# A causal mask added to the attention scores by one matmul per head instead of one per group of heads

**Trace summary.** One profiled execution on the slowest core, in us unless ns is written; L12 is line 12 of the kernel. 1 busy time (PEld: TensorE's weight loads), 2 busy tenths in 40 slices (PEclk: granted clock), 3 DMA queues, 4 the chain that ended last, 5 costly groups with the idle time before them and its releaser, 6 DMA issues.

```text
span 1027.5 us, 14728 instructions
## 1 busy us (share of the span) xinstructions
PE 964.7 (94%) x5536; PEld 816.0 (79%) x5536; DVE 659.4 (64%) x820; ACT 469.6 (46%) x700; POOL 52.9 (5%) x58
## 2 busy tenths in 40 slices
PE   4888999889999999999889999998999989999996
PEld 1566877679999987877679999996786779999995
DVE  3767798887455476656876455558545876554565
ACT  1254554545454444534344454443644725544440
POOL 2021110100000001000020000001000010000000
PEclk9999999999999999999999999999999999999998
DMA  9959766848646675511457655653543347456531
GB/s 289 285 151 306 200 210 219 303 149 284 203 165 191 207 256 110 192 62 51 134 149 241 205 172 180 202 190 117 171 144 99 116 156 263 166 188 207 178 123 42
DMA packets 105624, 186.93 MB, mean 182 GB/s; under 512 B 8433, under 2 KB 58625, under 8 KB 105553
## 3 DMA queue, kind: packets, MB, share of 16 engines
q1 hardware_dynamic: 100160, 176.28, 53.7%
q0 software_dynamic: 2592, 8.53, 2.9%
q10 hardware_dynamic: 2818, 1.40, 0.5%
HBM read 185.13 MB, written 1.05 MB: 181 GB/s over the span
## 4 chain that ended last, share of the span: by engine, by line
PE 76%; DVE 11%; issue 4%; ACT 4%; POOL 2%; DMA 1%; POOLq 0%; ACTq 0%; DVEq 0%
PE PJ L1723 13%; PE PJ L1724 13%; PE PJ L1725 13%; PE AT L1865 8%; PE AT L1864 8%; PE AT L1863 8%; DVE wlo L1041 2%; POOL rstd L444 2%; DVE acc L1062 1%; PE AT L1949 1%; PE AT L1714 1%; DMA raw<-in_w_out_dram 1%; ACT whi L557 1%; DVE bn L1123 1%; DVE x L1136 1%
## 5 line engine op out<-in xcount | busy, mean ns | idle before, releaser
L1041 DVE TENSOR_TENSOR wlo<-raw,whi 128x1024 fp32r<-128x1024 f32 x144 | 172.7, 1221 | 49.7 <-ACT whi L557 49.1
L1863 PE MATMUL AT<-hT_hi,whi 128*128 128x256 f32 x720 | 203.8, 283 | 0.0
L1865 PE MATMUL AT<-hT_hi,wlo 128*128 128x256 f32 x720 | 203.8, 283 | 0.0
L1864 PE MATMUL AT<-hT_lo,whi 128*128 128x256 f32 x720 | 203.7, 283 | 0.0
L1166 DVE TENSOR_TENSOR wlo<-raw,whi 128x1024 fp32r<-128x1024 f32 x144 | 169.9, 1222 | 32.2 <-ACT whi L615 31.4
L557 ACT ACTIVATE whi<-raw 128x1024 fp32r<-128x1024 f32 x144 | 146.3, 1054 | 58.1 <-DMA raw<-in_w_in_dram 36.1
L1723 PE MATMUL PJ<-whi,uhi 128*128 128x512 f32 x432 | 171.0, 396 | 1.7 <-DVE wlo L1041 0.9
L1724 PE MATMUL PJ<-wlo,uhi 128*128 128x512 f32 x432 | 169.1, 391 | 0.0
L1725 PE MATMUL PJ<-whi,ulo 128*128 128x512 f32 x432 | 168.7, 391 | 0.0
L615 ACT ACTIVATE whi<-raw 128x1024 fp32r<-128x1024 f32 x144 | 144.4, 1049 | 46.5 <-PE PJ L1725 43.9
L1723 PE MATMUL PJ<-whi,hT_hi 128*128 128x512 f32 (+1 forms) x336 | 139.5, 415 | 10.0 <-DVE hT_lo L1080 3.9
(11 more groups left out here) (291 smaller groups left out, 1024.7 us busy)
## 6 DMA issues: line engine op xcount, KB each, us to landing
raw<-in_mlp_w_dram SPq DMA_DIRECT2D x128, 512.0 KB, 4.7
raw<-in_w_ada_dram SPq DMA_DIRECT2D x48, 512.0 KB, 6.1
raw<-in_w_in_dram SPq DMA_DIRECT2D x32, 512.0 KB, 6.5
raw<-in_w_mlp_in_dram SPq DMA_DIRECT2D x32, 512.0 KB, 5.0
raw<-in_w_mlp_out_dram SPq DMA_DIRECT2D x32, 512.0 KB, 5.2
raw<-in_c_w_in_dram SPq DMA_DIRECT2D x24, 512.0 KB, 4.5
raw<-in_a_w_in_dram SPq DMA_DIRECT2D x12, 512.0 KB, 5.1
raw<-in_w_out_dram SPq DMA_DIRECT2D x8, 512.0 KB, 5.6
```

Source lines behind the costliest of these rows:

```text
L1041: tt(wlo[:, n % SPL, :], raw_slot(r), whi[:, n % SPL, :].bitcast(F32), ALU.subtract).then_inc(raw_done, 1)
L1863: mm(o, whi[:, s % SPL, c], hT_hi[:, k, :], start=first, stop=False, skip_group_check=True)
L1864: mm(o, whi[:, s % SPL, c], hT_lo[:, k, :], start=False, stop=False, skip_group_check=True)
L1865: ins = mm(o, wlo[:, s % SPL, c], hT_hi[:, k, :], start=False, stop=last, skip_group_check=True)
```

**Timings so far.**

| what | value |
|---|---|
| time, median of 3 runs | 1029.26 us (1026.39 to 1031.94) |
| the profiled execution's own time | 1029.26 us |
| its span in the trace | 1027.5 us |
| TensorE matmuls busy | 964.7 us, 94%, 5536 instructions |
| TensorE weight loads busy | 816.0 us, 79%, 5536 instructions |
| VectorE busy | 659.4 us, 64% |
| ScalarE busy | 469.6 us, 46% |
| mean DMA rate | 182 GB/s |
| mean granted TensorE clock | 0.985 of full speed |

**Computes.**

```python
for blk in range(s // Q_BLOCK):
    s0, s1 = blk * Q_BLOCK, (blk + 1) * Q_BLOCK
    logits = jnp.einsum('bhqd,bhkd->bhqk', qh[:, :, s0:s1], kh[:, :, :s1]).astype(jnp.float32) * scale
    logits = logits + cum[:, :, s0:s1, None] - cum[:, :, None, :s1]
    logits = jnp.where(q_pos >= k_pos, logits, -jnp.inf)
    p = jax.nn.softmax(logits, axis=-1).astype(v.dtype)
    outs.append(jnp.einsum('bhqk,bhkd->bhqd', p, vh[:, :, :s1]))
```

**Change tried.** The one mask matmul of a group goes. Each head's score product now starts its own accumulation, and a mask matmul of 128 columns, with the identity as weights, follows it and adds to the last 128 keys of that head. The group's semaphore `at_mm` is set by the last mask matmul instead of the last score matmul.

```diff
--- before.py
+++ after.py
@@ -1938,15 +1938,13 @@
                 if before:
                     pe.wait_ge(at_exp, before[-1] + 1)
                 kw = P * (t + 1)
-                n_heads = len(heads)
-                mm(AT[:, S_BANK[n], :].rearrange("p (u k) -> p u k", u=n_heads)[:, :, kw - P:kw], identb[:, :],
-                   negb[:, :].unsqueeze(1).broadcast_to([P, n_heads, P]), start=True, stop=False, skip_group_check=True)
                 for u, h in enumerate(heads):
                     rows = slice(0, 104) if fox else slice(0, 64)
                     q = qT[rows, h * S + t * P:h * S + (t + 1) * P]
                     k0 = h * S if fox else (1024, 1536)[br] + S * (h // 4)
                     o = AT[:, S_BANK[n], u * kw:(u + 1) * kw]
-                    ins = mm(o, q, kT[rows, k0:k0 + kw], start=False, stop=True, skip_group_check=True)
+                    mm(o, q, kT[rows, k0:k0 + kw], start=True, stop=False)
+                    ins = mm(o[:, kw - P:kw], identb[:, :], negb[:, :], start=False, stop=True)
                 ins.then_inc(at_mm, 1)
```

**Forecast.** The prediction took TensorE to bound the kernel: 30 added changes at about 0.045 us of exposed weight load, nothing for columns and nothing given back, made +1.4 us on 1029.3, so 1030.7 us, range 1026.5 to 1034.5.

**Effect.** The kernel now needs 0.91% more time.

| | before | after |
|---|---|---|
| time, median | 1028.79 us (1026.03 to 1031.94, 6 runs) | 1037.83 us (1036.09 to 1038.51, 6 runs) |
| ratio, with its 95% interval | | 1.0091 (1.0067 to 1.0114) |
| span of the profiled execution | 1027.5 us | 1038.4 us |
| its own time | 1029.26 us | 1040.25 us |
| its mean granted clock | 0.985 | 0.981 |

The kernel became slower by 9.0 us, 0.9%, outside the range of the prediction. The profiled execution of after is one of the longer ones (1040.25 us), so its trace shows 10.9 us of difference in the span, not 9.0.

The account below looks back on a forecast made before the run.

Parts of the forecast that it names:

- What bounds the kernel: Whole kernel: TensorE bounds it, on the chain of waits for 76% of the span; additions to its stream count nearly in full.
- No columns are added, and the order of mask and scores costs nothing: Mask matmuls: 6144 columns before and afterwards, so columns change nothing; DVE's maximum waits for the group's last matmul in either order.
- The price of an added mask: Score groups: the next head's f32 load, behind a 0.055 us mask, exposes about 0.045 us per added change, 1.4 us in all.
- The slow case: All 48 masks: neither load overlaps, 9.8 us against 2.6 us now, about 1036.5 us; slower by over 0.5% given 0.09.

**Why the prediction was wrong.**

**The main cause.** The change makes TensorE alternate, within the score groups of the second block, between products over 64 rows and mask matmuls over 128 rows: 40 more steps between the two forms, each about 0.12 us, 5 us in all, and more time at the half clock besides, 3.4 us. With the mask matmul cut to 64 rows in the second block (which leaves out the mask of queries 64 to 127), and every added matmul and load kept, the kernel took 1030.24 us instead of 1037.83 us, a ratio to the kernel before of 1.0000; a head with 128 keys went from 0.58 us back to 0.33 us. With the score products widened to 104 rows instead (which adds 40 foreign rows to the scores) it took 1027.03 us. At such a step the next weight load doesn't run ahead: in the second block the mask's load and its matmul both start at 478.91 us, while in the fox groups, whose products have 104 rows, the load starts 0.11 us ahead (88.17 and 88.28), and so it does with the mask of 64 rows (473.32 and 473.43). The page "TensorEngine Tiling (Array Packing)" of the Trainium skill, section "Tiling Modes", says: "Mode switching requires drain". The trace agrees in that a step has a price, (2.80 - 2.05) / 6 = 0.125 us in a group of four heads; that the 64-row products count as another mode, and that a drain is what takes this time, isn't shown by a run.

**The sum of the 9.0 us.** By the timelines, a group of four heads in the second block costs 0.92 us more (1.88 to 2.80), four times. A group of two, measured from its transposes to the second projection matmul behind it, went from 2.09 to 2.35 us, 0.26 us more, eight times. That is 5.8 us. The time lost to the granted clock grew by 3.4 us on average. Together they are 9.2 us, and the times differ by 9.0. The fox groups add 0.9 us by their timelines (2 x 0.21 + 4 x 0.11), which with per-head masks there alone didn't show in the times (1029.55 us against 1029.62). The executions give the same split without a timeline: time x mean granted clock, which leaves out what the lower clock costs, went from 1013.8 to 1019.3 us, 5.5 us, of which 40 steps at 0.125 us are 5.0. With the steps gone and the masks kept it was 1014.0 us.

**What bounds the kernel: right.** The prediction said that TensorE does and that what is added to its stream counts nearly in full. TensorE's busy time grew by 10.8 us and the span of the profiled execution by 10.9 us.

**No columns are added, and the order of mask and scores costs nothing: right.** With one mask for a group behind its scores the kernel took 1028.82 us beside 1029.62 us (its scores come out otherwise, its matmuls are of the same forms and number).

**The price of an added mask: wrong, and this is the step that failed.** The prediction put 0.045 us on each of the 30 added masks, 1.4 us in all, for a weight load that doesn't hide behind the short mask. It took that price from fox groups alone. There, by the timelines, it is the right kind of price and too low: 0.21 us for three added masks, 0.07 us each, and 0.11 us for the one of a group of two. But 20 of the 30 masks are in the second block, where one costs 0.92 / 3 = 0.31 us in a group of four heads and 0.26 us in a group of two. What the prediction had wrong is that a load hides behind the matmul in front whatever the two forms are. The trace of before held both signs. The instruction list gave 64 rows for two thirds of the score loads and 128 for the mask. And the 512-column mask of the second block kept its successor waiting 470.59 - 470.28 = 0.31 us, against 0.23 us in the fox group, with the same columns and engine: the 0.08 us is what one such step added there.

**The slow case: near in time, in part by luck.** It gave 1036.5 us if the loads around all 48 masks failed to overlap, and it was held unlikely. In the fox groups they do overlap: a head with all of them takes 0.33 us, where two passes at 0.10 us, a mask of 0.055 us, a load of 0.10 us and another 0.05 us would be 0.41 us. In the second block they don't, as said above, because of the row forms and not because the mask is short; a head takes 0.58 us there, more than those 0.41. The sum came within 1.3 us of the measured 1037.8 because it charged the fox groups too much, charged the second block too little, and left out the clock.

**The clock: not in the prediction.** It is 3.4 of the 9.0 us. In the profile of after the granted clock is at its lower level from 435.2 to 452.2 us, in that of before from 437.3 to 440.7 us. With the steps gone (mask of 64 rows) the mean loss was 16.4 us, with scores of 104 rows 14.8 us, against 19.1 us in the changed kernel and 15.7 us before. So the longer time at the half clock goes with the steps. How it divides over the groups stays open. Per-head masks in the group right behind the 32 small products alone made the kernel 2.0 us slower, with 2.7 us more lost to the clock; leaving them out of that group alone gave back 2.2 us, with 2.7 us less lost to it. That points to this group for most of the 3.4 us, but the error of each 2.7 is about 1 us, and single executions of equal code had 3.4 and 6.7 us of half clock in this stretch. The group ahead of the small products wasn't tried alone.

**To carry to other kernels.**

Before splitting or reordering small matmuls, read the row count in the form of each one and count how often the stream goes between 64 and 128 rows; here each such step cost 0.12 us, more than the mask that caused it (0.055 us, an estimate by its columns). If a small matmul has to stand between others, give it their row form, with rows that add nothing to the result, or gather it at one end of the group, as the kernel before does with one mask ahead of the scores (1029.62 us). A price read in one stage holds for another only where the forms are the same, so read one timeline for each form that the change touches.

**Not expected of the hardware.**

- A step between a product over 64 rows and one over 128 costs about 0.12 us at the full clock (0.58 us a head with two steps, 0.33 us without).
- A product over 104 rows has no such step to one over 128. Reading 40 foreign rows more in the second block's scores, which changes the scores, made the changed kernel 0.37% faster than the kernel before (ratio 0.9963, 0.9947 to 0.9979), with the same columns.
- A stretch at the half clock can hold dense matmuls too. In the kernel after, the clock fell 0.7 us into the 32 products of 15 columns and stayed at its lower level from 435.2 to 452.2 us, though TensorE is recorded as busy throughout; the projection's 512-column matmuls there start 0.43 us apart instead of 0.23 us.
